# Merge gates and branches with tokens on partitions in 512-column fills, and a transpose of the merged rows

**Profiler page.** The page is one execution under the profiler, slowest core; times in us unless marked ns, Lnnn a source line. Parts: engine busy times, 40 slices in busy tenths (PEclk is TensorE's granted clock), DMA queues, the critical chain, the costliest instruction groups (busy, mean ns, idle before and its releaser), DMA issues.

```text
span 365.8 us, 5224 instructions; the slowest of 8 cores (355.6 to 365.8 us)
## 1 busy us (share of the span) xinstructions
PE 313.7 (86%) x2022; PEld 265.1 (72%) x2022; DVE 221.1 (60%) x463; ACT 170.7 (47%) x315; POOL 27.4 (7%) x29
## 2 busy tenths in 40 slices
PE   3039995989986979999799989899996969999992
PEld 3039995945753757667698877888995959999791
DVE  1687784563465678456167576637866552755845
ACT  2336228674374652546432755445525234643512
POOL 0000000000000000000000111000000000268131
PEclk9998999899998999999989999999998989999998
DMA  7998839994441480000516170156155949664203
GB/s 177 331 332 309 289 102 289 325 312 149 178 172 60 137 322 2 0 1 2 215 73 222 38 316 2 30 202 229 39 190 189 323 161 309 232 218 134 111 0 115
DMA packets 17276, 62.48 MB, mean 171 GB/s; under 512 B 1970, under 2 KB 2148, under 8 KB 16996
## 3 DMA queue, kind: packets, MB, share of 16 engines
q1 hardware_dynamic: 16692, 60.58, 48.7%
q10 hardware_dynamic: 560, 1.57, 1.5%
HBM read 61.10 MB, written 1.05 MB: 170 GB/s over the span
## 4 chain that ended last, share of the span: by engine, by line
PE 51%; DVE 17%; DMA 14%; ACT 12%; issue 3%; POOL 2%; SPq 1%; DVEq 0%; ACTq 0%; POOLq 0%
PE bank L550 12%; PE bank L552 11%; PE bank L551 11%; PE bank L658 10%; DMA w_raw<-in_w_panels 6%; DMA ada_scale<-in_ada_t 5%; DVE w_lo L1155 4%; ACT tmp L1494 2%; ACT w_hi L1517 2%; DMA xr_raw<-in_x_rows 2%; PE bank L587 1%; DVE xt_lo L1020 1%; DVE ada_scale L976 1%; DMA gate_b_tile<-in_ada_t 1%; POOL m_lo L529 1%
## 5 line engine op out<-in xcount | busy, mean ns | idle before, releaser
L1155 DVE TENSOR_TENSOR w_lo<-w_raw,w_hi 128x1024 fp32r<-128x1024 f32 x52 | 62.7, 1229 | 39.9 <-ACT w_hi L1517 39.6
L550 PE MATMUL bank<-h_hi,w_hi 128*128 128x256 f32 (+1 forms) x192 | 58.6, 305 | 6.3 <-ACT gate_a L1697 3.5
L1517 ACT ACTIVATE w_hi<-w_raw 128x1024 fp32r<-128x1024 f32 x52 | 53.4, 1052 | 22.0 <-DMA w_raw<-in_w_panels 21.9
L551 PE MATMUL bank<-h_lo,w_hi 128*128 128x256 f32 (+1 forms) x192 | 56.7, 295 | 0.0
L552 PE MATMUL bank<-h_hi,w_lo 128*128 128x256 f32 (+1 forms) x192 | 56.5, 294 | 0.0
L550 PE MATMUL bank<-wkz_hi,xt_hi 128*128 128x272 f32 x96 | 31.3, 326 | 17.8 <-DVE xt_lo L1020 17.7
L550 PEld LDWEIGHTS bank<-h_hi,w_hi 128*128 128x128 f32 x192 | 38.6, 201 | 7.8 <-ACT gate_a L1697 3.7
L551 PEld LDWEIGHTS bank<-h_lo,w_hi 128*128 128x128 f32 x192 | 38.8, 202 | 0.3 <-issue 0.2
L552 PEld LDWEIGHTS bank<-h_hi,w_lo 128*128 128x128 f32 x192 | 38.6, 201 | 0.0
L550 PEld LDWEIGHTS bank<-wkz_hi,xt_hi 128*128 128x128 f32 x96 | 20.4, 212 | 19.4 <-DVE xt_lo L1020 15.6
L658 PE MATMUL bank<-xr_raw,kd 128*128 128x512 f32 x64 | 28.7, 593 | 2.1 <-DVE kd L1126 2.1
(11 more groups left out here) (250 smaller groups left out, 677.8 us busy)
## 6 DMA issues: line engine op xcount, KB each, us to landing
w_raw<-in_w_panels SPq DMA_DIRECT2D x52, 512.0 KB, 6.2
xt_raw<-in_x_cols SPq DMA_DIRECT2D x12, 512.0 KB, 13.3
xr_raw<-in_x_rows SPq DMA_DIRECT2D x12, 512.0 KB, 6.1
ada_shift<-in_ada_t SPq DMA_DIRECT2D x3, 1024.0 KB, 15.4
ada_scale<-in_ada_t SPq DMA_DIRECT2D x2, 1024.0 KB, 13.7
xt_raw_more<-in_x_cols SPq DMA_DIRECT2D x4, 512.0 KB, 7.9
gate_a_tile<-in_ada_t SPq DMA_DIRECT2D x4, 512.0 KB, 5.5
gate_b_tile<-in_ada_t SPq DMA_DIRECT2D x4, 512.0 KB, 6.5
```

The costliest lines, as they stand in the source:

```text
L550: mm(o, a_hi, b_hi, start=start, stop=False)
L551: mm(o, a_hi, b_lo, start=False, stop=False)
L1155: V.tensor_tensor(w_lo[:, r], w_raw[:, r], w_hi[:, r].bitcast(F32), ALU.subtract).then_inc(w_ready, 1)
L1517: A(w_hi[:, q % RING], w_raw[:, q % RING], ACT.Copy).then_inc(w_hi_ready, 1)
```

**Starting point.**

| | before |
|---|---|
| times of 2 runs | 366.17 and 378.84 us, median 372.5 us |
| the profiled execution: its own time | 367.59 us |
| the profiled execution: span of the slowest core (core 6) | 365.8 us |
| spans of the eight cores | 355.6 to 365.8 us |
| PE busy | 313.7 us, 86% |
| weight loads (PEld) busy | 265.1 us, 72% |
| VectorE (DVE) busy | 221.1 us, 60% |
| ScalarE (ACT) busy | 170.7 us, 47% |
| GpSimd (POOL) busy | 27.4 us, 7% |
| chain that ended last | PE 51%, DVE 17%, DMA 14%, ACT 12%, issue 3%, POOL 2% |

**Task.**

```python
h = rms_norm(x, g_norm) * (1.0 + scale[:, None, :]) + shift[:, None, :]
proj = h @ w_in
...
merge = jax.nn.sigmoid(zm).reshape(b, s, N_BRANCHES, D_MODEL)
merged = merge[:, :, 0, :] * (ya @ w_br_a) + merge[:, :, 1, :] * (yb @ w_br_b)
out = merged @ w_out
return x + gate[:, None, :] * out      # then the final rms_norm
```

**Patch.** The gates and branch products are computed with tokens on partitions: 8 fills of 512 columns in each of the two stages in place of 16 fills of 256. The merged rows of a group (128 tokens, 512 channels) are added on GpSimd, transposed by four TensorE transposes into a PSUM bank, and split from that bank, the high part by ScalarE and the low part by VectorE. The places of the splits, of the sums of the adaLN gate tiles and of the transposes of `ya` and `yb` are assigned anew to the fewer fills; of the next panel's four quarters, three are split beside the first fill of a panel and one beside the second, and two gate sums stand ahead of the splits of each of the fills ("zm", 2) to ("zm", 5).

```diff
 ORDER += [("ga", 0), ("ga", 1), ("vb", 0), ("vb", 1), ("s", 0), ("s", 1), ("gb", 0), ("gb", 1)]
-ORDER += [("zm", n) for n in range(16)]
-ORDER += [("br", n) for n in range(16)]
+ORDER += [("zm", n) for n in range(8)]
+ORDER += [("br", n) for n in range(8)]
 ORDER += [("out", n) for n in range(len(PIECES))]
...
     product = gate_a[:].rearrange("p (i k) n -> p i (k n)", i=TB)
+    gates = (product, gate_b[:].rearrange("p (i k) n -> p i (k n)", i=TB))
     small = place("small", [P, 280])
...
         elif kind == "zm":
-            panel, which = P_ZM[n // 4], place4[n % 4]
+            panel, which = P_ZM[n // 2], place2[n % 2]
         elif kind == "br":
-            panel = P_BR[n // 8]
-            which = {1: (0,), 3: (1,), 5: (2,), 7: (3,), 11: (0,), 13: (1,), 15: (2,)}.get(n, ())
+            panel, which = P_BR[n // 4], (n % 4,)
         elif n == 0:
-            panel, which = P_BR[1], (3, 4, 5, 6, 7)
+            panel, which = P_BR[1], (4, 5, 6, 7)
         else:
...
     LAST_FILLS = {P_QA: ("qa", 3), P_KVQ: ("qb", 1), P_GA: ("ga", 1), P_VB: ("s", 1), P_GB: ("gb", 1),
-                  **{panel: ("zm", 4 * j + 3) for j, panel in enumerate(P_ZM)}}
+                  **{panel: ("zm", 2 * j + 1) for j, panel in enumerate(P_ZM)}}
...
             if i % 2:
-                return acc_full, FILL["br", 8 * j + 6 + i // 2] + 1
+                return acc_full, FILL["br", 4 * j + 2 + i // 2] + 1
             return w_used, 3 * P_BR[0] + 2 * j + i // 2 + 1
...
-            def merge(n):
-                b = n % 2
+            def merge(g):
                 for branch in range(2):
-                    name = ("br", 8 * (n // 4) + 2 * (n % 4) + branch)
+                    name = ("br", 2 * g + branch)
                     pool.wait_ge(acc_free[FILL[name] % 2], freed(name))
-                T(tmp[:, b, :NT], tmp[:, b, :NT], tmp2[:, b * NT:(b + 1) * NT], ALU.add).then_inc(m_plain, 1)
-                pool.wait_ge(m_hi_ready, n + 1)
-                T(m_lo[:, n, :], tmp[:, b, :NT], m_hi[:, n, :].bitcast(F32), ALU.subtract).then_inc(m_ready, 1)
+                T(tmp[:, g % 2, :], tmp[:, g % 2, :], tmp2[:], ALU.add).then_inc(m_plain, 1)
...
-            def by_token(name, panel, a_hi, a_lo, t0, first, last_fill, c0=0, n=512, parts_ready=None):
+            def by_token(name, panel, a_hi, a_lo, t0, first, last_fill, c0=0, n=512, parts_ready=None, ks=ALL):
                 rows, cols = slice(t0, t0 + P), slice(c0, c0 + n)
-                return fill(name, panel, ALL, first, last_fill,
+                return fill(name, panel, ks, first, last_fill,
                             lambda o, k, wh, wl, st, sp_: three(o[:, :n], a_hi[:, k, rows], a_lo[:, k, rows], wh[:, cols], wl[:, cols], st, sp_),
...
                 last.then_inc(o_full, 1)
+            def merged_transpose(g):
+                pe.wait_ge(m_plain, g + 1)
+                if g >= 2:
+                    pe.wait_ge(m_ready, g - 1)
+                else:
+                    pe.wait_ge(yT_ready, KB)
+                for j in range(4):
+                    last = nc.tensor.transpose(ps_t[g % 2][:, j * P:(j + 1) * P], tmp[:, g % 2, j * P:(j + 1) * P], ident)
+                last.then_inc(mT_full, 1)
...
                 elif kind == "zm":
-                    transposed(name, P_ZM[n // 4], (n % 4) * P, h_hi, h_lo, NT, n % 4 == 0, n % 4 == 3)
+                    by_token(name, P_ZM[n // 2], h_hi, h_lo, HALO + (n % 2) * P, n % 2 == 0, n % 2 == 1)
                 elif kind == "br":
-                    j, branch = (n % 8) // 2, n % 2
+                    i, branch = (n % 4) // 2, n % 2
                     if n < 2:
                         pe.wait_ge(yT_ready, 4 + 4 * n)
-                    transposed(name, P_BR[n // 8], j * P, y_hi, y_lo, NT, j == 0, j == 3, ks=ALL[4 * branch:4 * branch + 4])
+                    by_token(name, P_BR[n // 4], y_hi, y_lo, i * P, i == 0, i == 1, ks=ALL[4 * branch:4 * branch + 4])
                 elif kind == "out":
                     i, c0, width = PIECES[n]
                     by_token(name, P_OUT[c0 // 512], m_hi, m_lo, i * P, i == 0, False, c0 % 512, width,
-                             (m_ready, [k + 1 for k in ALL]) if n == 0 else None)
+                             (m_ready, [i + 1 + 2 * (k // 4) for k in ALL]) if n < 2 else None)
...
                 ("zm", 1): [lambda: read_state(1)],
-                ("zm", 5): [lambda: y_transpose(4)],
-                ("zm", 6): [lambda: y_transpose(5)],
-                ("zm", 7): [lambda: y_transpose(6)],
-                ("zm", 8): [lambda: y_transpose(7)],
-                ("zm", 12): [gate_rows],
+                ("zm", 2): [lambda: y_transpose(4)],
+                ("zm", 3): [lambda: y_transpose(5)],
+                ("zm", 4): [lambda: y_transpose(6)],
+                ("zm", 5): [lambda: y_transpose(7)],
+                ("zm", 6): [gate_rows],
+                ("br", 2): [lambda: merged_transpose(0)],
+                ("br", 4): [lambda: merged_transpose(1)],
+                ("br", 6): [lambda: merged_transpose(2)],
+                ("out", 0): [lambda: merged_transpose(3)],
             }
...
-            def merge(n):
-                b = n % 2
+            def merge_term(n):
+                g, branch = n // 2, n % 2
+                half, i = g // 2, g % 2
                 if n == 0:
-                    for m in (14, 15):
+                    for m in (6, 7):
                         dve.wait_ge(frees(("zm", m)), freed(("zm", m)))
-                if n >= 2:
-                    dve.wait_ge(m_ready, n - 1)
-                half, j = n // 4, n % 4
-                names_ = [("br", 8 * half + 2 * j + branch) for branch in range(2)]
-                V.scalar_tensor_tensor(tmp[:, b, :NT], gate_a[:, n, :], 1.0, full(names_[0])[:, :NT], ALU.add, ALU.mult
-                                       ).then_inc(frees(names_[0]), 1)
-                splits(names_[1])
-                V.scalar_tensor_tensor(tmp2[:, b * NT:(b + 1) * NT], gate_b[:, n, :], 1.0, full(names_[1])[:, :NT], ALU.add, ALU.mult
-                                       ).then_inc(frees(names_[1]), 1)
+                if branch == 0:
+                    if g >= 2:
+                        dve.wait_ge(mT_full, g - 1)
+                    dst = tmp[:, g % 2, :]
+                else:
+                    if g:
+                        dve.wait_ge(m_plain, g)
+                    dst = tmp2[:]
+                V.scalar_tensor_tensor(dst, gates[branch][:, i, half * 512:(half + 1) * 512], 1.0, full(("br", n))[:],
+                                       ALU.add, ALU.mult).then_inc(frees(("br", n)), 1)
+            def merged_low(g):
+                half, i = g // 2, g % 2
+                these = (slice(None), slice(4 * half, 4 * half + 4), slice(i * P, (i + 1) * P))
+                dve.wait_ge(m_hi_ready, g + 1)
+                V.tensor_tensor(m_lo[these], ps_t[g % 2][:].rearrange("p (k n) -> p k n", n=P), m_hi[these].bitcast(F32),
+                                ALU.subtract).then_inc(m_ready, 1)
...
                     dve.wait_ge(gate_row_ready, 1)
-                    dve.wait_ge(m_ready, KB)
+                    dve.wait_ge(mT_full, 3)
                 scaled = tmp[:, n % 2, :width]
...
             normalise_output()
-            for n in range(2, 16):
+            for n in range(2, 8):
+                if n < 6:
+                    gate_sum(2 * n - 4)
+                    gate_sum(2 * n - 3)
                 splits(("zm", n))
-                if 5 <= n < 9:
-                    y_low(n - 1)
-                if n < 10:
-                    gate_sum(n - 2)
-                if n == 10:
+                if 2 <= n < 6:
+                    y_low(n + 2)
+                if n == 6:
                     dve.wait_ge(gate_summed, KB)
                     link(V.tensor_tensor(gate_col, gate_col, mod_col[:, 16:24], ALU.add))
                     V.tensor_scalar(gate_col, gate_col, 0.5, None, ALU.mult).then_inc(gate_summed, 1)
-            for n in range(KB):
-                merge(n)
+            for n in range(8):
+                merge_term(n)
+                splits(("br", n))
+                if n in (2, 4, 6):
+                    merged_low(n // 2 - 1)
             splits(("out", 0))
+            merged_low(3)
             residual(0)
...
             def merge_gate(n):
-                panel, b = n // 4, n % 4
-                dst = (gate_a, gate_b)[panel % 2]
-                A(dst[:, 4 * (panel // 2) + b, :], full(("zm", n))[:, :NT], ACT.Tanh, scale=0.5).then_inc(frees(("zm", n)), 1)
+                panel, i = n // 2, n % 2
+                c0 = 512 * (panel // 2)
+                A(gates[panel % 2][:, i, c0:c0 + 512], full(("zm", n))[:], ACT.Tanh, scale=0.5).then_inc(frees(("zm", n)), 1)
+            def merged_high(g):
+                half, i = g // 2, g % 2
+                act.wait_ge(mT_full, g + 1)
```

(25 more changed lines are left out.)

**Forecast.** The prediction took the feeding of weight quarters to TensorE in the gate stage as deciding. Its terms, -3 +2.5 +4.5 and about 1 us of lowered clock, made 5 us more than the profiled 367.6: 372.5 us, range 362 to 381.

**Effect.** Slower: a run takes 5.4% more time than it did.

The kernel became slower. The changed kernel took 398.22 us as the median of all its 11 runs and 385.78 us at best, the kernel before 367.93 us (366.17 at best). Six of those 11 runs lost ten to twenty microseconds more on one die or on both, at a lower clock, and are left out of the ratio, which is 1.054 of before, with an interval of 1.0493 to 1.0587. The profiled execution took 386.85 us.

The account below looks back on a forecast made before the run.

Parts of the forecast that it names:

- The path is weight feeding in the gate stage, held back by the order of the sums: Gate stage: paired sums behind low splits delay the load queue, the quarter of about 274 going at about 284; +4.5 us.
- The end of the gate stage: Last gate fill: ends 4 to 5 us later, partly absorbed by longer fills, plus about 1 us of lowered clock.
- Savings by the longer fills, 2 to 4 us of slack: Gate stage: longer fills need their four quarters over 5 us and not 3, worth 2 to 4 us.
- Matmul issue, -3 us: TensorE, gate and output stages' rates: 576 short matmuls become 288 long ones, 64 us against 61, saving about 3 us.
- Transposes, +2.5 us: TensorE: sixteen transposes and their starts add about 2.5 us, nearly all on the path, as TensorE is full there.
- The merge chain on GpSimd gives little: GpSimd's merging of rows: nearly hidden before, so shortening it gives little; no size given.
- The other side, 360 us with the stalls gone: Gate stage: loads keep ahead of longer fills, stalls of 3.1 and 2.0 us and low clock vanish; 360 us, faster 0.15.

**Why the prediction was wrong, and what made the kernel slower.**

The main cause of the measured outcome is the order of VectorE's program in the gate stage, the stretch of the `zm` fills. The fills were merged two to one, and what stood beside them was assigned anew. By that, work that others wait for came to stand behind low splits (VectorE's `w_lo` of a weight quarter), and these wait for quarters that the load queue had not yet issued. There are two such places. One is the gate column, two VectorE operations of 0.17 us that finish the eight sums of the adaLN gate, for which TensorE waits with its gate row, 16 matmuls. With the column put ahead of the splits, and nothing else changed, the ratio to before fell from 1.054 to 1.027 (1.022 to 1.033), 10 us. The other is the gate sums themselves: the next gate tile, and the quarter behind it in the queue, are loaded only when a sum is done. With the sums put back between their old splits as well, the ratio fell to 1.013 (1.005 to 1.021), another 6.1 us. All 512-column fills and all transposes were in that kernel.

So the two places cost about three quarters of the loss, and nearly all of the loss in the gate stage. Here is how long the gate stage and the branch stage (the `br` fills) took, in us, as the median over the eight cores of each profiled execution:

| kernel | gate stage | branch stage |
|---|---|---|
| before | 58.9 | 23.8 |
| changed | 78.3 | 25.0 |
| changed, gate column first | 66.4 | 26.6 |
| changed, gate column first and sums back | 60.3 | 27.8 |
| before, sums paired as in the changed kernel | 66.4 | 26.1 |
| before, without gate tiles and sums | 51.3 | 25.1 |
| changed, without gate tiles and sums | 60.0 | 25.6 |
| changed, without them and with the column first | 51.9 | 26.3 |

- **The path is weight feeding in the gate stage, held back by the order of the sums: right, and the size near in part by luck.** The prediction said that the second pair of sums stands behind low splits and holds back the queue, that quarter 31 goes out at about 284 us instead of 274, and that the gate stage ends 4 to 5 us late by this. It went out at 286.1, 11.7 us later than before. But only 6.4 us of that come from the pairing: 11.3 us lay between quarters 30 and 31 in place of 4.9. The other 5.3 us were there when quarter 30 went out (274.88 against 269.53), 2.2 of them ahead of the gate stage. The rest is a late start of the sums, which the prediction had not named: they follow the normalisation of `yb`, and this follows the matmuls on the recurrent state that stand behind the second gate fill, now twice as long (they began at 265.30 in place of 258.00). Also, the gate tile that the prediction gave as the one behind quarter 30, issued at 281.47, is the second behind it: one went out at 274.06. The fill ahead of the gate row ended at 310.2 us, against 305.1 for the same work before (306.8 less the 1.7 us from the gate row's start to the next matmul), so 5.1 us late, of which the stage itself made 2.9. The paired sums put into the kernel before made it 3.9 us slower (378.2 against 374.4).
- **The end of the gate stage: the step that failed.** The prediction let the stage end 4 to 5 us late and gave 1 us to a lowered clock. It ended 17.6 us late. The prediction followed the sums through VectorE's program and never the gate column behind them, which the diff shows at n == 6 after the splits of quarters 36 to 38. In the kernel before it stood ahead of those, was done at 301.0 us, and nobody waited for it. After, TensorE stood for 10.4 us before the gate row, since quarter 38 landed at 317.9, behind the final row and the residual. The gate row then took 3.78 us in place of 1.95, and the next three matmuls 1.3 us together in place of 0.7, so 2.4 us more went to the clock.
- **Savings by the longer fills, 2 to 4 us of slack: not seen.** The longer fills do need their quarters later. But with both orders put right the gate stage took 60.3 us against 58.9, and TensorE had nine waits for low splits, 10.7 us in all, where the kernel before had two waits of 3.5 us.
- **Matmul issue, -3 us: right.** In a full stretch of ten microseconds the kernel before has 86 matmuls of 256 columns and the kernel after 45 of 512. That is 67 us for 576 of them and 64 us for 288.
- **Transposes, +2.5 us: right, though no row stood behind the number.** The branch stage took 25.0 us against 23.3 on the slowest core, although its matmuls took 1.2 us less. The three groups of four transposes in it took about 2.1 us without their waits, and the fourth, in the output stage, 0.4 us.
- **The merge chain on GpSimd gives little: right, but for a small wait.** TensorE waited for GpSimd's additions ahead of those three groups, 1.1 us in all, which the sum had not. From the end of the gate stage to the end the kernels differ by 1.7 us, and the branch stage makes this up.
- **The other side, 360 us with the stalls gone:** it took the gate tiles out of the queue altogether to remove them. That made the kernel before 361.2 us, for 370.9 on that chip, so its stalls were worth 9.7 us, a little more than the 7.6 us that this rival had claimed.

The clock fell behind each of the long waits. In the kernel after, the window from 290 to 300 us, behind a wait of 5.6 us, was granted 0.66, and those from 310 to 330 us, around the wait of 10.4 us, 0.74. Matmuls of 512 columns started 0.42 us apart at 324.5 us and 0.23 us apart at 325.5, so the engine went from 1.2 to 2.4 GHz in that stretch. The Trainium skill, "TensorE: Matmul & The Clock Gate", Part 1, says that "the default state is throttled, and activity releases the throttle"; the trace agrees.

Two things stay open. The first is what is left when both orders are put right, 1.3%: most of it stands in the branch stage, which took 27.8 us against 23.8, and 25.0 in the changed kernel. On the slowest core TensorE waited 2.7 us for low splits there, and none in the changed kernel. That the quarters had had time to land during the wait of 10.4 us would explain it, but no run shows it. The second is whether the 512-column form costs anything by itself. Without the gate tiles and with the column first it stood at 0.984 of before, on one chip, and the 256-column kernel without the tiles at 0.974, on another: 4 us. Gate and branch stage together differ by less, 78.1 us against 76.4, and the slowest core had begun its gate stage 5.2 us later (254.98 against 249.77), ahead of all that was changed. So the form cost about 2 us in these two executions, at a mean granted clock of 0.943 and 0.933 (medians of the two dies) against 0.963 and 0.956. TensorE waited only 1.1 us there, and yet the clock was under 1 for most of the stretch, 0.81 to 0.91 in eight of the ten windows from 250 to 350 us; on the other chip the 256-column kernel had 0.81 in three windows and 0.88 to 1.00 in the others. Neither the chip nor the form has been shown as the cause of that.

**What to carry to other kernels.**

When fills are merged, list for every engine's program what each small operation stands behind, and what the thing ahead of it waits for. An operation that needs no weights (a sum that frees a ring slot, a column that another engine waits for) goes ahead of the splits that do. Follow the queue as a loop: a load behind a load that waits for a sum that stands behind the previous load's split pays a whole load's latency per turn, here 7 to 11 us. When fills become longer, look also at what keeps its place behind a fill of the same number: it comes as much later, here the start of the sums. And a wait that costs TensorE 10 us costs some more in the clock behind it, here 2.4 us.

**What the runs showed of the hardware.**

GpSimd's addition of the merged rows took longer than the kernel before would lead one to think, where its eight additions of half the size took 0.73 to 0.75 us each. Here are GpSimd and VectorE in the kernel after.

```profile
336.38 1.22 DVE L1167 TENSOR_TENSOR w_lo<-w_raw,w_hi 128x1024 fp32r<-128x1024 f32 x1
336.62 2.12 POOL L526 TENSOR_TENSOR tmp<-tmp,tmp 128x512 f32<-128x512 f32 x1 [104.98 <-DVE tmp L1353]
...
364.89 1.29 POOL L538 TENSOR_TENSOR gate_a<-res,final_row 128x512 f32<-128x512 f32 x1 [6.56 <-DVE res L1374]
```

A two-input operation of 128x512 took 1.29 us on GpSimd where VectorE had no two-input operation of that size beside it. All four additions of the same shape took 2.12 to 2.14 us, each begun beside a low split of VectorE. The first began at 336.62 and ended at 338.74, which is the end of that split (337.6) and 1.1 to 1.2 us more, so about as if it had done its work behind the split. The Trainium skill, "SBUF — State Buffer", section "SBUF: two separate sides", says that a VectorE operation with two SBUF inputs and a GpSimd operation that reads SBUF hold a shared port pair in turn, and that the later one is blocked; the trace agrees. It cost little here, since TensorE waited 1.1 us in all for these additions.
